# An input projection whose 13 own-token tiles go from three split float32r matmuls to one plain float32 matmul

## What was changed

The short tiles no longer use split operands. The first stage adds `h_hi` and `h_lo` of the own window to a plain float32 `h_own`, on VectorE, and a short tile is one float32 matmul per feature block from the uncut weights. Only full tiles are still cut, so ScalarE and GpSimd leave out 13 cuts each. The three high slots of the ring, not needed until tile 7, first hold raw weights too (`early`), so that the first seven tiles are loaded in the first stage. A short tile takes a single PSUM bank, a full one a set of three; the queries lie in the set of tile 16, the gated tiles in the other set than tile 18. TensorE waits for the last users of the banks that it writes, no longer for tile s - 2. `yT` shares its place with `h_own`, so its two Silu move behind the last tile.

```diff
+        self.early = [at(f"{tag}_early{s}", [P, KD, P], F32, offset=place(self.RAW + s)) for s in range(self.HIGH)]
@@ load_norm_rows
-                for s in range(WeightRing.RAW):
-                    sp.dma_start(ring.raw[s][:], w[:, :, s * P:(s + 1) * P]).then_inc(next_in[s], 16)
+                for s, place in enumerate(ring.raw + ring.early):
+                    sp.dma_start(place[:], w[:, :, s * P:(s + 1) * P]).then_inc(next_in[s], 16)
...
-                act.wait_ge(next_in[0], 16)
-                act.copy(ring.hi[0][:], ring.raw[0][:]).then_inc(next_cut, 1)
...
-                dve.wait_ge(next_cut, 1)
-                dve.tensor_tensor(ring.lo[0][:], ring.raw[0][:], ring.hi[0][:].bitcast(F32), ALU.subtract)
+                dve.wait_ge(scaled, tiles)
+                dve.wait_ge(lo_done, tiles)
+                dve.tensor_tensor(h_own[:], h_hi[:, :, T - WIN:T].bitcast(F32), h_lo[:, :, T - WIN:T].bitcast(F32), ALU.add)
@@ project_and_convolve
+        fulls = [s for s in range(N) if full(s)]
+        rank = {s: n for n, s in enumerate(fulls)}
+        high = lambda s: ring.hi[rank[s] % ring.HIGH]
+        LOADED = ring.RAW + ring.HIGH
+        slot = lambda s: s if s < ring.RAW else (s - LOADED) % ring.RAW
+        before_in_slot = lambda s: s - LOADED if s < LOADED + ring.RAW else s - ring.RAW
+        raw_of = lambda s: ring.early[s - ring.RAW] if ring.RAW <= s < LOADED else ring.raw[slot(s)]
+        banks = {s: (rank[s] % 2, range(NG)) for s in fulls}
+        banks.update({s: (0 if s < 4 else 1, [s % NG if s < 4 else s - 4]) for s in range(LOADED)})
+        banks.update({s: (banks[KEYS[0]][0], [s - QUERIES[0]]) for s in QUERIES})
+        banks.update({s: (1 - banks[KEYS[2]][0], [s - GATED[0]]) for s in GATED})
+        held = lambda s: {(banks[s][0], g) for g in banks[s][1]}
+        users_of = lambda s: sorted({max(u for u in range(s) if b in held(u)) for b in held(s) if any(b in held(u) for u in range(s))})
...
-                for s in range(ring.RAW, N):
-
-                    sp.wait_ge(multiplied, s - ring.RAW + 1)
-                    sp.dma_start(ring.raw[s % ring.RAW][:], w[:, :, column(s):column(s) + P]).then_inc(w_in[s % ring.RAW], 16)
+                for s in range(LOADED, N):
+
+                    sp.wait_ge(multiplied, before_in_slot(s) + 1)
+                    sp.dma_start(raw_of(s)[:], w[:, :, column(s):column(s) + P]).then_inc(w_in[slot(s)], 16)
...
                 for s in range(1, N):
-                    cut(s)
+                    if full(s):
+                        cut(s)
...
                 keep_clock(pe, m, main[1][:, 0], 6)
                 for s in range(N):
-                    if s > 0:
-                        pe.wait_ge(w_lo, s)
-                    if s >= 2:
-
-                        wait_taken(pe, s - 2)
+                    if full(s):
+                        pe.wait_ge(w_lo, rank[s] + 1)
+                    else:
+                        wait_landed(pe, s)
+                    for user in users_of(s):
+                        wait_taken(pe, user)
                     for k in range(KD):
-                        for n, (a, c) in enumerate(((ring.hi, h_hi), (ring.hi, h_lo), (ring.lo, h_hi))):
-                            for g in range(NG if full(s) else 1):
-                                cols, width = (group(g), TG) if full(s) else (slice(T - WIN, T), WIN)
-                                last = pe.matmul(main[s % 2][:, g, 0:width], a[s % len(a)][:, k], c[:, k, cols],
-                                                 start=(k == 0 and n == 0), stop=(k == KD - 1 and n == 2))
+                        if full(s):
+                            for n, (a, c) in enumerate(((high(s), h_hi), (high(s), h_lo), (ring.lo[slot(s)], h_hi))):
+                                for g in range(NG):
+                                    last = pe.matmul(wide_of(s)[:, g], a[:, k], c[:, k, group(g)],
+                                                     start=(k == 0 and n == 0), stop=(k == KD - 1 and n == 2))
+                        else:
+                            last = pe.matmul(short_of(s), raw_of(s)[:, k], h_own[:, k], start=(k == 0), stop=(k == KD - 1))
...
@@ ScalarE
                 def cut(s):
-                    act.wait_ge(w_in[s % ring.RAW], 16 * (s // ring.RAW + 1))
-                    if s >= ring.HIGH:
-                        act.wait_ge(multiplied, s - ring.HIGH + 1)
-                    act.copy(ring.hi[s % ring.HIGH][:], ring.raw[s % ring.RAW][:]).then_inc(w_hi, 1)
+                    wait_landed(act, s)
+                    act.wait_ge(multiplied, 1 + (fulls[rank[s] - ring.HIGH] if rank[s] >= ring.HIGH else ring.RAW + rank[s]))
+                    act.copy(high(s)[:], raw_of(s)[:]).then_inc(w_hi, 1)
...
-                cut(1)
-                cut(2)
                 act.copy(m.head_hl[:], m.head_wide[:]).then_inc(head_cut, 1)
...
-                    if s + 2 < N:
+                    if s + 2 < N and full(s + 2):
                         cut(s + 2)
...
-                        for j in range(2):
-                            act.activation(m.yT[:, j], gate_own[:, j], ACT.Silu, scale=m.cols_a[:, LN_G + j:LN_G + j + 1],
-                                           bias=m.cols_a[:, LN_B + j:LN_B + j + 1])
                 take(N - 1)
+                for j in range(2):
+                    act.activation(m.yT[:, j], gate_own[:, j], ACT.Silu, scale=m.cols_a[:, LN_G + j:LN_G + j + 1],
+                                   bias=m.cols_a[:, LN_B + j:LN_B + j + 1])
```

More of the change, by code:

```diff
@@ L278, in __init__, with load_norm_rows @@
         self.hi = [at(f"{tag}_whi{s}", [P, KD, P], F32R, offset=place(self.RAW + s)) for s in range(self.HIGH)]
+        self.early = [at(f"{tag}_early{s}", [P, KD, P], F32, offset=place(self.RAW + s)) for s in range(self.HIGH)]
         assert place(self.RAW + self.HIGH) <= O_H
-def load_norm_rows(nc, m, h_hi, h_lo):
+def load_norm_rows(nc, m, h_hi, h_lo, h_own):
     with Phase(nc) as ctx:
@@ L302, in load_norm_rows @@
         ring = WeightRing(nc, ctx, "in", O_W)
-        next_in = [nc.alloc_semaphore(f"in_w_in{s}") for s in range(WeightRing.RAW)]
+        next_in = [nc.alloc_semaphore(f"in_w_in{s}") for s in range(WeightRing.RAW + WeightRing.HIGH)]
         ps_t = [ctx.enter_context(nc.psum_tensor(f"ld_ps_t{s}", [P, KD, P], F32)) for s in range(2)]
@@ L306, in load_norm_rows @@
         (ident_in, g_in, const_in, params_in, gate_cols_in, w_hi_cut, w_lo_cut, scaled, turned, hi_done, lo_done, multiplied, copied,
-         cleared, cols_turned, cols_done, warm, next_cut, rows_made) = semaphores(
+         cleared, cols_turned, cols_done, warm, rows_made) = semaphores(
              nc, ctx, "ident_in", "ld_g_in", "const_in", "params_in", "wv_gate_cols_in", "wv_hi_cut", "wv_lo_cut", "ld_scaled",
              "ld_turned", "ld_hi_done", "ld_lo_done", "rows_multiplied", "rows_copied", "rows_cleared", "cols_turned",
-             "cols_done", "ld_warm", "ld_next_cut", "ld_rows_made")
+             "cols_done", "ld_warm", "ld_rows_made")
         x_in = semaphores(nc, ctx, *[f"x_in{n}" for n in range(4)])
@@ L510, in load_norm_rows, with project_and_convolve @@
     return ring, next_in
-def project_and_convolve(nc, m, h_hi, h_lo, begun):
+def project_and_convolve(nc, m, h_hi, h_lo, h_own, begun):
     with Phase(nc) as ctx:
@@ L546, in project_and_convolve @@
         sb = put("sb", [P, 9, NS, KB - 1])
-        in_x = Place(nc, "px", O_X, O_SCR)
+        in_x = Place(nc, "px", O_YT + KD * WIN * 4, O_SCR)
         sq_a = in_x("sq_a", [P, 2, OWN])
@@ L590, in project_and_convolve, with wait_landed @@
         group = lambda g: slice(g * TG, (g + 1) * TG)
+        wide_of = lambda s: main[banks[s][0]][:, :, 0:TG]
+        short_of = lambda s: main[banks[s][0]][:, banks[s][1][0], 0:WIN]
+        def wait_landed(eng, s):
+            if ring.RAW <= s < LOADED:
+                eng.wait_ge(w_in[s], 16)
+            else:
+                eng.wait_ge(w_in[slot(s)], 16 * (1 if s < ring.RAW else (s - LOADED) // ring.RAW + 2))
         w_a = lambda j, tap, n=1: m.cols_a[:, CONV_A_W + 2 * tap + j:CONV_A_W + 2 * (tap + n - 1) + j + 1:2]
@@ L671, in cut @@
                 def cut(s):
-                    pool.wait_ge(w_hi, s)
-                    pool.tensor_tensor(ring.lo[s % ring.RAW][:], ring.raw[s % ring.RAW][:],
-                                       ring.hi[s % ring.HIGH][:].bitcast(F32), ALU.subtract).then_inc(w_lo, 1)
+                    pool.wait_ge(w_hi, rank[s] + 1)
+                    pool.tensor_tensor(ring.lo[slot(s)][:], raw_of(s)[:], high(s)[:].bitcast(F32),
+                                       ALU.subtract).then_inc(w_lo, 1)
                 gathered = iter(range(NPAGE))
                 for s in range(1, N):
-                    cut(s)
+                    if full(s):
+                        cut(s)
                     if s == 2:
@@ L803, in _ @@
                 for s in range(N):
-                    if s > 0:
```

(37 more changed lines are left out.)

## The program it belongs to

```python
h = rmsnorm(x, p['g_pre_mix'][l])
proj = h @ p['w_in'][l]                       # 1024 -> N_IN
a_val, a_gate, qkv_b, z_b, beta_raw, alpha_raw, qkv_c, f_raw = jnp.split(proj, SPLITS, axis=-1)
u = a_val * jax.nn.sigmoid(a_gate)            # then a causal depthwise convolution, layernorm, silu
cb, new_buf_b = causal_dwconv(qkv_b, buf_b, p['conv_b_w'][l])   # width 4, then silu, l2norm of q and k
o_d, new_s = gated_delta_rule(...)            # output gated by silu(z_b)
o_f = forgetting_attention(qf, k_all, v_all, logf_all, past_len)
mix = jnp.concatenate([y_a, y_b, y_c], axis=-1) @ p['w_out'][l]
x = x + rmsnorm(mix, p['g_post_mix'][l])
f = (jax.nn.silu(h @ p['w_gate'][l]) * (h @ p['w_up'][l])) @ p['w_down'][l]
```

## The kernel as it stood

| | |
|---|---|
| median of 3 runs | 662.62 us (662.25 to 663.56) |
| the profiled execution | 665.12 us, span of its slowest core (core 7) 663.1 us |
| spans of the 8 cores | 649.1 to 663.1 us |
| mean granted TensorE clock | 0.910 on core 7, 0.945 on core 3 |
| TensorE (PE) busy | 599.2 us, 90% of the span |
| VectorE (DVE), ScalarE (ACT), GpSimd (POOL) busy | 300.0, 175.8, 177.3 us |
| the second stage on TensorE | 74.5 to 259.3 us |

### Its profile

One profiled execution on the slowest core, in us unless ns is written; L12 is line 12 of the kernel. 1 busy time (PEld: TensorE's weight loads), 2 busy tenths in 40 slices (PEclk: granted clock), 3 DMA queues, 4 the chain that ended last, 5 costly groups with the idle time before them and its releaser, 6 DMA issues. The chain is left out here.

```text
span 663.1 us, 11831 instructions; the slowest of 8 cores (649.1 to 663.1 us)
## 1 busy us (share of the span) xinstructions
PE 599.2 (90%) x4945; PEld 557.1 (84%) x4945; DVE 300.0 (45%) x676; ACT 175.8 (27%) x323; POOL 177.3 (27%) x138
## 2 busy tenths in 40 slices
PE   1999899999989999789999998987686999999994
PEld 1998699999979997588989998973456899999993
DVE  3763427545482402656687665732543331111013
ACT  3552533122232115133323333211331120000002
POOL 0530585112214323555455432002800000000000
PEclk9999955999975998789999998976787999999998
DMA  7670143112113140531333000003801999999900
GB/s 200 194 181 1 49 103 98 33 33 53 44 48 81 33 108 37 122 103 52 91 93 81 13 14 13 2 1 97 283 20 50 279 288 304 289 300 300 318 2 32
DMA packets 61341, 73.67 MB, mean 111 GB/s; under 512 B 5195, under 2 KB 51928, under 8 KB 61285
## 3 DMA queue, kind: packets, MB, share of 16 engines
q1 hardware_dynamic: 58651, 68.27, 35.8%
q0 software_dynamic: 2336, 4.17, 2.7%
q10 hardware_dynamic: 302, 0.49, 0.2%
HBM read 71.66 MB, written 1.33 MB: 110 GB/s over the span
## 5 line engine op out<-in xcount | busy, mean ns | idle before, releaser
L813 PE MATMUL pc_main<-h_hi,in_whi 128*128 128x342 f32 (+1 forms) x320 | 86.5, 344 | 1.5 <-DVE full L995 1.5
L674 POOL TENSOR_TENSOR in_wlo<-in_raw,in_whi 128x1024 fp32r<-128x1024 f32 x21 | 49.8, 2375 | 135.4 <-ACT in_whi L826 135.3
L813 PE MATMUL pc_main<-h_lo,in_whi 128*128 128x342 f32 (+1 forms) x320 | 84.8, 338 | 0.0
L813 PE MATMUL pc_main<-h_hi,in_wlo 128*128 128x342 f32 (+1 forms) x320 | 84.3, 337 | 0.0
L2154 PE MATMUL mf_ps<-mf_h,st_raw 128*128 128x129 f32 x672 | 76.7, 274 | 0.0
L2154 PEld LDWEIGHTS mf_ps<-mf_h,st_raw 128*128 128x128 f32 x672 | 75.8, 191 | 0.0
L813 PEld LDWEIGHTS pc_main<-h_hi,in_whi 128*128 128x128 f32 x320 | 65.8, 223 | 2.3 <-issue 1.9
L813 PEld LDWEIGHTS pc_main<-h_lo,in_whi 128*128 128x128 f32 x320 | 66.6, 222 | 0.2 <-issue 0.2
L813 PEld LDWEIGHTS pc_main<-h_hi,in_wlo 128*128 128x128 f32 x320 | 66.3, 222 | 0.0
L1358 DVE COPY_PREDICATED df_tt<-c_levels,dl_ps 128x384 f32<-128x384 int32 x64 | 37.9, 592 | 52.3 <-PE dl_ps L1502 49.0
L1479 PE MATMUL dl_ps<-df_tt,dl_lt 128*128 128x128 f32 x384 | 52.6, 293 | 6.9 <-DVE df_tt L1350 6.9
(11 more groups left out here) (429 smaller groups left out, 944.7 us busy)
## 6 DMA issues: line engine op xcount, KB each, us to landing
in_raw<-in_w_in SPq DMA_DIRECT2D x22, 512.0 KB, 3.9
st_raw<-in_w_gate SPq DMA_DIRECT2D x11, 1024.0 KB, 14.3
st_raw<-in_w_up SPq DMA_DIRECT2D x11, 1024.0 KB, 16.7
st_raw<-in_w_down SPq DMA_DIRECT2D x11, 1024.0 KB, 14.5
d_rows<-delta_rows SPq DMA_DIRECT2D x8, 768.0 KB, 6.4
ld_x<-in_x_rows SPq DMA_DIRECT2D x8, 512.0 KB, 7.2
st_raw<-in_w_out SPq DMA_DIRECT2D x4, 1024.0 KB, 10.7
bias<-c_rows SPq DMA_DIRECT2D x6, 512.0 KB, 7.1
```

The source lines that it names most:

```text
L674: pool.tensor_tensor(ring.lo[s % ring.RAW][:], ring.raw[s % ring.RAW][:], ring.hi[s % ring.HIGH][:].bitcast(F32), ALU.subtract).then_inc(w ...
L813: last = pe.matmul(main[s % 2][:, g, 0:width], a[s % len(a)][:, k], c[:, k, cols], start=(k == 0 and n == 0), stop=(k == KD - 1 and n == 2))
```

## Forecast, written ahead of the run

The prediction took TensorE, never idle and at half clock in the first short tiles, as the bound. Its terms, 15 + 6 + 0.5, summed to some 21.5 us less, for a time of 641 us, range 634 to 651.

## On the chip

Change in run time: -3.1%.

| | before | after |
|---|---|---|
| median of all 10 executions | 671.91 us | 661.58 us |
| lowest and highest | 662.25, 709.76 us | 640.59, 713.38 us |
| profiled execution | 665.12 us | 640.22 us |
| span of its slowest core | 663.1 us (core 7) | 638.3 us (core 0) |
| granted clock by core | 0.910 to 0.945 | 0.944 to 0.957 |

The ratio is 0.969, with a 95% interval of 0.964 to 0.975: the kernel is 3.1% faster, some 20 us. In five of the ten executions before and seven of the ten after, the cores of one die or of both ran at a lower clock and the time was some 20 us or more longer; these are left out of the ratio and are in the medians, so that 661.58 us and 640.22 us are both times of the kernel after.

What follows compares the result with a forecast made beforehand.

Steps and rivals of the forecast that it cites:

- TensorE is never idle and sets the pace: Seven short tiles at the start of the stage: TensorE alone bounds them, 36.2 us at half the clock.
- the large term: First seven tiles and start of the first wide tile: full clock instead of half, about 19 us less.
- The clock step: Short tiles: narrow split matmuls lost TensorE's clock, plain float32 holds 1.00; seven tiles should take 15.5 us plus side work.
- The rival: TensorE's new waits drop the clock all the same, late Silu delays the next stage: 665 us; chance of slower 0.03.
- The new waits of the sixth and seventh tile: Side matmuls there now wait for VectorE's convolutions and ScalarE's squares, which had slack: 4 us back.
- A short tile at full clock: One short tile as plain float32: 16 records of 0.138 us, 2.2 us instead of 2.7.
- The queries: Three query tiles: the 1.54 us wait for tile 12's convolution goes, spreads still wait for VectorE; 6 us less.
- the "3 us or more" of the forecast: Query tiles: the spreads still wait for VectorE, 3 us or more.
- The gated tiles: Gated tiles gain 1.4 us, mostly taken by the sample's own score and two late Silu; 0.5 us in the sum.
- the 15 of the forecast: First seven tiles and start of the first wide tile: about 19 us less, 4 us back for new waits, net 15.

## Afterwards

### Why the prediction was right in its direction and wrong in its time

The prediction was a fall from 662.62 to 641 us, with 634 to 651 us as the range. The measured ratio of 0.969 (0.964 to 0.975) is near its 0.967, and the profiled execution took 640.22 us, but the median of all ten executions is 661.58 us, outside the range. The step that failed for the time was the base of the sum: the 21.5 us were subtracted from 662.62 us, the median of three executions of the kernel before that all lay within 662.25 to 663.56 us. In ten executions the same kernel's median was 671.91 us, 9.3 us higher, and the median of the kernel after lies 21 us above its own lowest time of 640.59 us. The step that failed in the mechanism was that TensorE is never idle in the first seven tiles and that its halved clock is all that makes them long; it is taken up below.

**The main cause.** Most of the gain lies in the first seven short tiles, which fell from a mean of 34.4 to 19.6 us. It takes two things together, plain matmuls that keep TensorE's full clock, and the absence of the cuts on GpSimd, whose results TensorE waited for and beside which VectorE ran slower. What each does alone, by the time of these seven tiles:

| short tiles | short tiles' weights cut | not cut |
|---|---|---|
| split float32r matmuls | 32.5 to 36.8 us (before, 665.12 us) | 36.2 to 38.8 us on seven cores, 24.2 on one (664.66 us) |
| plain float32 matmul | 31.5 to 32.4 us (655.02 us) | 19.2 to 20.2 us (after, 640.22 us) |

The times of the whole kernel are those of the profiled executions. Both kernels of the last column also have the new order of the PSUM banks and the early loads. With the cuts kept, plain matmuls saved about 1%; without cuts, the split matmuls saved nothing. Together they saved 3.1%. There were two limits of almost equal height, the halved clock (36 us and more) and what the cuts cause (near 32 us), and taking away either one leaves the other.

**"TensorE is never idle and sets the pace": true of half the cores.** I read this from the slowest core, where the clock was 0.50 and no wait showed. On four other cores the clock was 1.00 for the first 20 to 25 us, and TensorE waited for GpSimd's cuts (0.60 to 1.98 us each) and for VectorE (2.95 to 3.65 us). The forecast named the clock as the whole of the large term. With plain matmuls and all cuts kept, the clock from 72 to 107 us was 0.83 to 0.91, where the cores at half clock had had 0.58 to 0.61; that is most of the benefit, and the seven tiles still needed 31.5 us or more, with 3.9 to 5.2 us of waits for cuts and 4.8 to 6.3 us for VectorE.

**The clock step: right where it was read.** The forecast said that narrow split matmuls lose the clock and plain ones hold it. Split matmuls of 162 columns lost it even with nothing to wait for: with no cuts, TensorE was busy for 20.00 of 20.00 us on one core, at a mean clock of 0.63, and on another it was busy from 85 to 110 us at 0.50. After the change the first 20 us ran at 1.00 on all eight cores; in a second profiled execution one core of eight had 0.91. The rival, that the new waits drop the clock all the same, didn't come about here. But in the kernel before four cores of eight kept the clock for 20 to 25 us with the split matmuls, and with split matmuls and no cuts one core of eight kept it throughout (two of eight in another execution): what decides between the two stays open.

**The new waits of the sixth and seventh tile: 4 us forecast, 1.19 us measured.** The forecast took VectorE's work at its length before. But before, VectorE's instructions were stretched while GpSimd cut: five taps took 8.99 us in one place and 1.39 us in another. Twelve of GpSimd's 21 cuts went away, and in the seven tiles most of the stretch with them. Shown by putting two subtractions that nobody waits for into the kernel after: two products of 0.33 us then took 4.96 us, the wait grew to 5.53 us, and the seven tiles took 25.7 us or more. The Trainium skill, in "SBUF — State Buffer" under "Who interferes with whom", says that a VectorE instruction with two inputs in SBUF contends with a GpSimd instruction that reads SBUF, and that the one that issues first blocks the other for its whole length. By that rule, the trace agrees for these products: both have their inputs in SBUF, the subtractions began 0.03 us ahead of them, and they ended with the subtractions. That the order of issue alone decides doesn't fit the tap of 6.51 us in the kernel before: it began at 95.89 us, while GpSimd issued a DMA and 1.65 us ahead of two subtractions, and ended with the second of them. There the measurement decides.

**A short tile at full clock: right.** 0.138 us a record was the estimate, 0.141 us was measured, 2.26 us a tile instead of 2.68.

**The queries: 6 us forecast, 1.6 us measured.** The 19.9 us were read from one core, and only two of the eight were that slow; the mean was 17.0 us. On the core that was read they fell from 19.8 to 16.2 us. After the change they take 15.4 us in the mean, of which TensorE waits 3.63 us for VectorE, the "3 us or more" of the forecast.

**Left out of the forecast: 3.3 us at the full tiles 7 to 12**, which take 77.3 instead of 80.6 us. Some 1.7 us are the start of tile 7 at half clock, which the forecast had in its large term, at 0.8 us (about 19 less 36.2 - 18.0 = 18.2). Another 1.4 us are a wait for VectorE behind tile 12, 1.44 to 1.46 us on all eight cores before and gone after; why it went wasn't tested.

**The gated tiles: 0.5 us forecast, 0.3 us measured.** From their first to their last matmul they fell from 9.6 to 8.4 us, and the way from there to the next stage grew from 1.6 to 2.5 us, by as much as the two Silu that now lie there (0.87 us).

**The sum came near in part by luck.** The mean span of the eight cores fell by 22.5 us, and 21.5 us had been forecast. The first seven tiles and the start of tile 7 gave 16.5 us for the 15 of the forecast: 17 us less on the four cores at half clock but 12.4 to 13.4 us on the others, for which the forecast had no account, and a wait 2.8 us smaller than forecast. The queries gave 4.4 us less than forecast, and about as much came from what the forecast didn't have: 1.4 us behind tile 12 and 2.3 us behind the projection.

Not settled: the kernel with plain matmuls and cuts took 12 us longer over the seven tiles than the kernel after, and its waits for cuts and for VectorE sum to 9.3 to 11.4 us on the eight cores. How much of the wait for VectorE comes from its stretched instructions and how much from the old rule that tile 7 needs the bank of tile 5 is open; the bank order alone wasn't tried. The kernel with split matmuls and no cuts had columns of `h` as weights, and the one with plain matmuls and cuts the low parts of the weights; whether values bear on the clock wasn't tested. And the stages behind the projection took 2.3 us less on average, within their spread over the cores (393 to 408 us before), without a cause that was tested.

### What to carry to other kernels

Look at the stretch on all cores before pricing a change: the slowest core may show one limit (here half the clock) and its neighbours another of almost the same height (here the cuts on GpSimd), and then each half of a change alone gives nothing or 1% where both give 3%. When work leaves GpSimd, price VectorE's instructions beside it by their undisturbed length, since they shrink as well. And take the base of a forecast from more than three executions: here the median of ten was 9.3 us above that of three.

### What the runs showed of the hardware that was not expected

- In the kernel before TensorE's clock fell from 1.00 to 0.50 on one core while it was busy for 36.00 of 36.00 us, with split matmuls of 162 columns; with plain float32 ones it was 1.00 over the same tiles on all eight cores. It isn't idle time alone that loses the clock.
- Identical programs on the eight cores part ways: with split matmuls and no cuts, one core ran the seven tiles at full clock in 24.2 us and another at half clock in 38.8 us.
- Two 0.33 us VectorE products beside two 2.4 us GpSimd subtractions took 4.96 us together: each product waited for one subtraction, so GpSimd's work took no longer than elsewhere and VectorE bore all of the delay.
- One VectorE tap of the kernel before took 6.51 us, 95.89 to 102.40 us, though it began before both of the GpSimd subtractions that it outlasted (97.54 to 102.24 us): an instruction of VectorE that is held up can also be held up by work of GpSimd that begins later.
